# VectorE's order in an attention step: scaling the older unit's probabilities ahead of the newest unit's row maxima

## The chip, the cores and the metric

The kernel runs on one core of a Trainium2 chip. The metric is the device time of one execution in microseconds (us). A core has the engines TensorE (PE: matmuls, and PEld, its weight loads), VectorE (DVE), ScalarE (ACT), GpSimd (POOL) and SyncE (SP). Each has its own queue of instructions, which it takes in order; they wait for each other by semaphores.

## The reference

Two networks run one after the other on 256 tokens of width 1024. The first is a block of causal attention (a softmax with forgetting for 8 heads, a stick-breaking one for 8), attention to a memory of 256 rows (4 heads), and a mixture of 16 experts. The second has two layers on 256 latent and 256 context tokens; each layer has a mixer (A: attention with a sink value, B: a convolution, C: attention by the difference of two softmaxes, D: attention with a positional bias) and a feed-forward part. What matters here is the softmax of the attentions:

```python
s = jnp.einsum('bqhmd,bkhmd->bhmqk', q, k).astype(jnp.float32) * (C_QK_DIM ** -0.5)
p = jax.nn.softmax(s, axis=-1)
w = (p[:, :, 0] - lam * p[:, :, 1]).astype(v.dtype)
return jnp.einsum('bhqk,bkhd->bqhd', w, v)
```

These are the C heads; the others have one softmax for each head.

## The kernel before

All engines' programs are written out by hand. Attention is cut into units: a unit is one block of 128 queries of two heads (or of one C head, with its two softmaxes, or of one cross head). There are four runs of units: `fox_units` (forgetting, 8), `cross_units` (8), `mix_units[0]` (32: first 16 for the context tokens with 256 keys, in the order 8 C, 4 A, 4 D, then 16 for the latent tokens with 512 keys in the same order) and `mix_units[1]` (16, latent, 512 keys). Each run is a pipeline of steps i on three engines:

- TensorE (`pe_attention`): the scores of unit i (L1307, and L1312 for masks and biases), the transposes of the scaled probabilities of unit i-2 (L1324, they wait for `probs_ready`), the product with the values for unit i-3 (L1341), then a fill: work of other parts (`pe_ada` L913, or pieces planned for the step).
- ScalarE (`act_attention`): the exponentials of unit i (L1354, two of them, each with a sum by row; L1357 for the sink), which wait for `negmax_ready` of unit i and, since there are four probability buffers, for the transposes of two units before; then the copies of the transposed probabilities of unit i-2 (L1366), the group's output, and a fill.
- VectorE (`dve_attention`): the negated row maxima of unit i over both of its score banks (L1382, for A also L1385 and L1386 with the sink), which wait for `scores_ready`; the low part of a finished group's output (L1392, `xn_lo`); the scaling of unit i-1, which waits for `exp_ready` of its last exponential: the sink's sum (L1399, A alone), the reciprocal (L1400), and either one multiplication for each head (L1404) or, in C, L1408 and L1410; then a fill: pieces of the layer norm or of a norm (L1179 to L1182, L1638, L1678, L1706, L1713), or w_lo (L791), which splits a weight tile of the next matmul.

Score banks and probability buffers are rings of four (three for cross), so TensorE may be two units ahead. What VectorE does is one queue: an instruction that waits holds all that stand behind it.

Of the kernel before, what the change touches and what calls it, by code (L numbers as in the profile page):

```python
# [7 lines left out]
F32 = mybir.dt.float32  # L8
# [3 lines left out]
ALU = mybir.AluOpType  # L12
AX = mybir.AxisListType
# [3 lines left out]
D = 1024  # L17
# [230 lines left out]
def mixer_program(nc, a, out, counts):  # L248
# [6 lines left out]
    high_slot, high_before, n, held = {}, {}, 0, {}  # L255
    for name in split_names:
        if name[0] in ("gate", "up", "down"):
            slot, n = ("gate", "up", "down").index(name[0]) if name != ("down", EXPERTS - 1) else 0, 1
        else:
            slot, n = n % HIGH_SLOTS, n + 1  # L260
# [24 lines left out]
    with ExitStack() as ctx:  # L285
# [3 lines left out]
        def signal(name):  # L289
            return Signal(ctx, nc, name, counts)  # L290
# [65 lines left out]
        nmax = lambda s, n=1: small[:, s % 8:s % 8 + n]  # L356
        rsum = lambda s, n=1: small[:, 8 + s % 8:8 + s % 8 + n]
        rinv = lambda s, n=1: small[:, 16 + s % 8:16 + s % 8 + n]
        esink = lambda s, n=1: small[:, 24 + s % 8:24 + s % 8 + n]
        bf = small[0:F_ROWS, 32:33]  # L360
        sink = small[:, 40:48]
        nsink = small[:, 48:56]
# [33 lines left out]
        act_out = signal("act_out")  # L396
        dve_out = signal("dve_out")
# [38 lines left out]
        scores_ready = signal("scores_ready")  # L436
        negmax_ready = signal("negmax_ready")
# [75 lines left out]
        def scores(qk, nk, extra=()):  # L513
            return dict(qk=qk, nk=nk, extra=extra)
# [7 lines left out]
        def group(name, banks=1):  # L522
            groups[name] = dict(bank=group_no[0] % banks, no=group_no[0], banks=banks)
            group_no[0] += 1
            return groups[name]
# [8 lines left out]
        for h in range(0, FOX_H, 2):  # L534
            if h % 4 == 0:
                g = group(("fox", h // 4))
            for t in range(ST):
                nk = (t + 1) * P
                subs, parts = [], []
# [8 lines left out]
        for h in range(X_HEADS):  # L548
            g = group(("cross", h), 2)
            for t in range(ST):  # L550
                s = scores([(xq[:, 2 * h + c, t * P:(t + 1) * P], xk[:, 2 * h + c, :]) for c in range(2)], S)
# [4 lines left out]
        for l in range(LAYERS):  # L556
            for stream in MIX_STREAMS[l]:
                lo = stream * S
                nk = 2 * S - lo
                blocks = range(lo // P, 4)  # L560
                qt = lambda t: slice(lo + t * P, lo + (t + 1) * P)
                g = group(("C", l, stream))
                for h in range(0, 4, 2):
                    for t in range(ST):
                        waiting = []
                        for x in (h, h + 1):
                            subs = []
                            for m in range(2):
# [5 lines left out]
                                                     group=("C", l, stream), last=x == 3 and t == 1))  # L574
                g = group(("A", l, stream))
                for pair in ((0, 3), (1, 2)):
                    for t in range(ST):
                        subs, parts = [], []
                        for i, h in enumerate(pair):
                            kv = slice((h // 2) * HD, (h // 2) * HD + HD)  # L580
                            extra = []
                            if stream == 0:
# [5 lines left out]
                                                 last=pair == (1, 2) and t == 1,  # L588
                                                 sink=slice(l * 4 + pair[0], l * 4 + pair[1] + 1, step)))
                g = group(("D", l, stream))  # L590
                for h in range(0, 4, 2):
                    for t in range(ST):
                        subs, parts = [], []
                        for x in (h, h + 1):
                            extra = []
                            if stream == 0:
# [4 lines left out]
                                                 last=h == 2 and t == 1))  # L601
# [20 lines left out]
        score_bank = lambda unit, s: bank[4 + s % score_ring(unit)]  # L622
        score_pair = lambda s, nk: score_banks[:, (s % 4) * 512:(s % 4) * 512 + 1024].rearrange("p (m k) -> p m k", m=2)[:, :, 0:nk]
# [750 lines left out]
        def dve_attention(dve, units, fill=lambda i: None):  # L1374
            own = Step(dve, dve_step)
            for i in range(len(units) + 4):
                if i < len(units):
                    unit = units[i]
                    s0, n, nk = unit["s"][0], len(unit["subs"]), unit["subs"][0]["nk"]
                    dve.wait_ge(*scores_ready.at(unit["u"]))  # L1380
                    src = score_pair(s0, nk) if n == 2 else score_bank(unit, s0)[:, 0:nk]
                    ins = dve.tensor_reduce(nmax(s0, n), src, AX.X, ALU.max, negate=True)  # L1382
                    if "sink" in unit:
                        own.ready(ins)
                        own.ready(dve.tensor_tensor(nmax(s0, n), nmax(s0, n), nsink[:, unit["sink"]], ALU.min))  # L1385
                        ins = dve.tensor_tensor(esink(s0, n), nmax(s0, n), sink[:, unit["sink"]], ALU.add)  # L1386
                    ins.then_inc(*negmax_ready.mark(unit["u"]))
                if i >= 4 and units[i - 4]["last"] and units[i - 4]["group"][0] in ("cross", "A", "D"):
                    g = units[i - 4]["group"]
                    dve.wait_ge(*act_out.at(("group", g)))  # L1390
                    hi, lo, o = group_target(g)
                    dve.tensor_tensor(lo, o, hi.bitcast(F32), ALU.subtract).then_inc(*dve_out.mark(("group", g)))  # L1392
                if 1 <= i < len(units) + 1:
                    unit = units[i - 1]
                    nk = unit["subs"][0]["nk"]
                    s0, n = unit["s"][0], len(unit["subs"])
                    dve.wait_ge(*exp_ready.at(unit["s"][-1]))
                    if "sink" in unit:
                        own.ready(dve.tensor_tensor(rsum(s0, n), rsum(s0, n), esink(s0, n), ALU.add))  # L1399
                    own.ready(dve.reciprocal(rinv(s0, n), rsum(s0, n)))  # L1400
                    for p in unit["parts"]:
                        s = p["s"]
                        if p["lam"] is None:
                            dve.tensor_scalar(prob(s)[:, 0:nk], prob(s)[:, 0:nk], rinv(s), None, ALU.mult)\  # L1404
                               .then_inc(*probs_ready.mark(p["p"]))
                        else:
                            l = p["lam"]
                            own.ready(dve.tensor_scalar(prob(s + 1)[:, 0:nk], prob(s + 1)[:, 0:nk], rinv(s + 1),  # L1408
                                                        lam[:, l:l + 1], ALU.mult, ALU.mult))
                            dve.scalar_tensor_tensor(out=prob(s)[:, 0:nk], in0=prob(s)[:, 0:nk], scalar=rinv(s),  # L1410
                                                     in1=prob(s + 1)[:, 0:nk], op0=ALU.mult, op1=ALU.add)\
                               .then_inc(*probs_ready.mark(p["p"]))
                if i < len(units) + 3:
                    fill(i)

        def group_target(g):
            o = bank[groups[g]["bank"]][:, :].rearrange("p (c t) -> p c t", c=2)
            if g[0] == "cross":
                c0, t0 = 2 * g[1], 0
            else:  # L1420
                c0, t0 = {"A": 0, "D": 6}[g[0]], g[2] * S
            return xn_hi[:, c0:c0 + 2, t0:t0 + S], xn_lo[:, c0:c0 + 2, t0:t0 + S], o
# [1625 lines left out]
        def _(dve):  # L3048
# [55 lines left out]
            own.ready(dve.tensor_scalar(final_w, final_w, EPS, 1.0 / D, ALU.add, ALU.mult))  # L3104
            dve_router_weights(dve)
            dve_attention(dve, fox_units, lambda i: dve_ada(dve, ada_planned("fox", i - 2)))
            dve_stick(dve)
            dve_feed(dve, ("xkv", 0))
# [32 lines left out]
            def cross_fill(dve, i):  # L3141
# [3 lines left out]
                if i >= 7:  # L3145
                    dve_feed(dve, ("xo", 0), (i - 7) // 2)

            dve_attention(dve, cross_units, lambda i: cross_fill(dve, i))
            dve_feed(dve, ("xo", 0), 1)
            for j in range(4):  # L3150
# [49 lines left out]
            for l in range(LAYERS):  # L3200
# [4 lines left out]
                for place, j in enumerate(W2_ORDER):  # L3205
# [6 lines left out]
                    if place == CONV_FROM - 1:  # L3212
                        dve_glu(dve, l)
                    dve_taps(dve, l, place)
                dve_attention(dve, mix_units[l], lambda i: mix_fill(dve, l, i))
                finish_plan(l, "dve", dve)
                amps(l, 1)
# [66 lines left out]
```

## Time and profile before

| | us |
|---|---|
| three runs, median (lowest to highest) | 1577.53 (1575.12 to 1580.93) |
| the profiled execution, its own time | 1573.64 |
| its span, first to last instruction | 1571.9 |

The span is what the profile shows; 1.74 us lie around it. Engine busy times in it are in the first group of rows below. In the rows of a timeline the columns are: start (us from the span's start), length (us), engine, line, operation, what it writes and reads, how many; in brackets how long the engine was idle just before, and what ended that.

### The profile page before, as it was taken

How to read it: one execution, taken by the hardware profiler on the slowest of the kernel's cores; microseconds unless marked ns; L12 is line 12 of the kernel's file. 1: busy time of each engine (PE TensorE's matmuls, PEld its weight loads, DVE VectorE, ACT ScalarE, POOL GpSimd, SP SyncE). 2: the span in 40 equal slices, each digit the busy share in tenths (PEclk: the TensorE clock that was granted, in tenths of full speed). 3: DMA queues.
4: the chain of work that ended last, by engine and by line, in shares of the span. 5: the costliest groups of instructions: out<-in, count | busy, mean ns of one | idle time of the engine just before them, and what ended most of it. 6: DMA issues, size and time to landing. Idle time of an engine off the chain costs nothing.

```text
span 1571.9 us, 23568 instructions
## 1 busy us (share of the span) xinstructions
PE 1505.8 (96%) x9883; PEld 1272.2 (81%) x9883; DVE 891.0 (57%) x1249; ACT 709.5 (45%) x1069; POOL 134.1 (9%) x157
## 2 busy tenths in 40 slices
PE   7999999999999999988999999999998998999998
PEld 6986997868887788646778888888778966899998
DVE  5633656567776769778263342342257858555554
ACT  5526653346665454567333212222236447443434
POOL 3002000010000136201100000000003400000000
PEclk9999999999999999899999999999999999999999
DMA  9478558599998252501524232332263350555552
GB/s 308 139 250 258 163 186 271 168 288 275 275 298 283 73 186 81 161 1 6 129 81 132 83 108 89 99 108 74 94 181 108 108 161 1 162 182 173 183 174 68
DMA packets 228945, 242.28 MB, mean 154 GB/s; under 512 B 13096, under 2 KB 222472, under 8 KB 228712
## 3 DMA queue, kind: packets, MB, share of 16 engines
q1 hardware_dynamic: 226704, 238.19, 47.3%
q0 software_dynamic: 1600, 2.37, 2.3%
q8 instruction: 78, 1.28, 0.4%
q10 hardware_dynamic: 536, 0.22, 0.1%
q14 instruction: 27, 0.22, 0.0%
HBM read 239.71 MB, written 1.05 MB: 153 GB/s over the span
## 4 chain that ended last, share of the span: by engine, by line
PE 86%; DVE 8%; ACT 4%; issue 2%; DMA 1%; ACTq 0%; DVEq 0%; SPq 0%
PE bank L802 19%; PE bank L804 19%; PE bank L803 19%; PE score_banks L1307 2%; PE bank L1964 2%; PE bank L1971 2%; PE bank L1341 2%; PE bank L1967 2%; DVE small L1382 1%; PE bank L878 1%; PE score_banks L913 1%; PE bank L1324 1%; PE bank L879 1%; PE bank L880 1%; DVE w_lo L791 1%
## 5 line engine op out<-in xcount | busy, mean ns | idle before, releaser
L791 DVE TENSOR_TENSOR w_lo<-raw,w_hi 128x2048 fp32r<-128x2048 f32 (+1 forms) x144 | 331.0, 2299 | 213.5 <-ACT w_hi L779 212.5
L802 PE MATMUL bank<-xn_hi,w_hi 128*128 128x256 f32 (+1 forms) x1232 | 406.4, 330 | 7.1 <-issue 4.2
L804 PE MATMUL bank<-xn_hi,w_lo 128*128 128x256 f32 (+1 forms) x1232 | 403.7, 328 | 0.0
L803 PE MATMUL bank<-xn_lo,w_hi 128*128 128x256 f32 (+1 forms) x1232 | 403.6, 328 | 0.0
L779 ACT ACTIVATE w_hi<-raw 128x2048 fp32r<-128x2048 f32 (+1 forms) x144 | 271.7, 1887 | 128.2 <-PE bank L804 96.1
L802 PEld LDWEIGHTS bank<-xn_hi,w_hi 128*128 128x128 f32 x1232 | 234.6, 190 | 29.3 <-issue 6.6
L804 PEld LDWEIGHTS bank<-xn_hi,w_lo 128*128 128x128 f32 x1232 | 234.6, 190 | 20.2
L803 PEld LDWEIGHTS bank<-xn_lo,w_hi 128*128 128x128 f32 x1232 | 234.6, 190 | 20.1
L802 PE MATMUL bank<-hid_hi,w_hi 128*128 128x256 f32 (+1 forms) x416 | 137.7, 331 | 2.6 <-DVE hid_lo L1876 1.9
L803 PE MATMUL bank<-hid_lo,w_hi 128*128 128x256 f32 (+1 forms) x416 | 136.4, 328 | 0.0
L804 PE MATMUL bank<-hid_hi,w_lo 128*128 128x256 f32 (+1 forms) x416 | 136.4, 328 | 0.0
L1811 DVE SCALAR_TENSOR_TENSOR xT<-bank,mod,xT 128x256 f32<-128x256 f32 x96 | 40.6, 478 | 122.1 <-PE bank L804 115.9
L1382 DVE TENSOR_REDUCE small<-score_banks 128x2 f32<-128x1024 f32 (+3 forms) x64 | 58.0, 906 | 74.8 <-PE score_banks L1307 38.5
L1354 ACT ACTIVATE work<-score_banks,small 128x512 f32<-128x512 f32 (+2 forms) x120 | 68.8, 578 | 69.4 <-DVE small L1382 52.4
L1794 ACT ACTIVATE proj<-bank 128x512 f32<-128x512 f32 (+1 forms) x60 | 31.4, 558 | 132.3 <-PE bank L804 116.7
L802 PEld LDWEIGHTS bank<-hid_hi,w_hi 128*128 128x128 f32 x416 | 79.0, 190 | 11.8 <-DVE hid_lo L1876 3.1
L804 PEld LDWEIGHTS bank<-hid_hi,w_lo 128*128 128x128 f32 x416 | 79.0, 190 | 6.9
L803 PEld LDWEIGHTS bank<-hid_lo,w_hi 128*128 128x128 f32 x416 | 79.0, 190 | 6.8
L1870 ACT ACTIVATE hid_hi<-work 128x1024 fp32r<-128x1024 f32 (+1 forms) x22 | 18.7, 849 | 141.7 <-DVE work L1886 141.7
L1591 POOL TENSOR_TENSOR proj<-proj 128x512 f32<-128x512 f32 (+1 forms) x60 | 71.1, 1186 | 62.1 <-ACT proj L1581 58.9
L802 PE MATMUL bank<-w_hi,xn_hi 128*128 128x256 f32 x256 | 73.2, 286 | 0.0
L803 PE MATMUL bank<-w_lo,xn_hi 128*128 128x256 f32 x256 | 72.4, 283 | 0.0
(450 smaller groups left out, 2502.3 us busy)
## 6 DMA issues: line engine op xcount, KB each, us to landing
raw<-in_w_ada SPq DMA_DIRECT2D x48, 1024.0 KB, 5.8
raw<-in_w_in SPq DMA_DIRECT2D x30, 1024.0 KB, 6.5
raw<-in_w_gate SPq DMA_DIRECT2D x22, 1024.0 KB, 5.4
raw<-in_w_up SPq DMA_DIRECT2D x22, 1024.0 KB, 5.4
raw<-in_w_exp_down SPq DMA_DIRECT2D x16, 1024.0 KB, 7.6
raw<-in_w_down SPq DMA_DIRECT2D x16, 1024.0 KB, 5.3
raw<-in_w_out SPq DMA_DIRECT2D x12, 1024.0 KB, 5.7
raw<-in_w_exp_up SPq DMA_DIRECT2D x12, 1024.0 KB, 9.1
```

Source lines behind the costliest of these rows:

```text
L779: act.activation(w_hi[:, high_slot[name], 0:k * cols], raw[:, raw_slot[r], 0:k * cols], ACT.Copy)\
L791: dve.tensor_tensor(w_lo[:, raw_slot[r], 0:k * cols], raw[:, raw_slot[r], 0:k * cols], w_hi[:, high_slot[name], 0:k * cols].bitcast(F32), ...
L802: pe.matmul(o, s_hi, m_hi, start=i == 0, stop=False)
L803: pe.matmul(o, s_hi, m_lo, start=False, stop=False)
L804: last = pe.matmul(o, s_lo, m_hi, start=False, stop=i == n - 1)
L1307: last = pe.matmul(score_bank(unit, s)[:, 0:sc["nk"]], q, k, start=n == 0, stop=n == len(sc["qk"]) - 1)
L1341: last = pe.matmul(o, vals[b], by_block(p["p"])[:, b, :], start=b == 0, stop=b == nb - 1)
L1354: last = act.activation(prob(s)[:, 0:nk], score_bank(unit, s)[:, 0:nk], ACT.Exp, bias=nmax(s), accum_out=rsum(s))
L1382: ins = dve.tensor_reduce(nmax(s0, n), src, AX.X, ALU.max, negate=True)
L1591: pool.tensor_tensor(acc(1), acc(1), term(l, k), ALU.add).then_inc(*term_added.mark((l, k)))
L1811: last = dve.scalar_tensor_tensor(out=x, in0=src, scalar=mod[:, name[1], g, s:s + 1], in1=x, op0=ALU.mult, op1=ALU.add)
L1964: pe.matmul(o, x_hi[:, c, :], hi, start=c == 0, stop=False, skip_group_check=True)
```

## The change

In `dve_attention` the block that scales unit i-1 is moved ahead of the block with the row maxima of unit i and ahead of the low part of the output. The fill stays last. Nothing else differs; lines 1377 to 1412 get other numbers (maxima L1382 → L1402, sink L1385 and L1386 → L1405 and L1406, low part L1392 → L1412, sink sum L1399 → L1383, reciprocal L1400 → L1384, scaling L1404 → L1388, L1408 → L1392, L1410 → L1394).

```diff
         def dve_attention(dve, units, fill=lambda i: None):
             own = Step(dve, dve_step)
             for i in range(len(units) + 4):
-                if i < len(units):
-                    unit = units[i]
-                    s0, n, nk = unit["s"][0], len(unit["subs"]), unit["subs"][0]["nk"]
-                    dve.wait_ge(*scores_ready.at(unit["u"]))
-                    src = score_pair(s0, nk) if n == 2 else score_bank(unit, s0)[:, 0:nk]
-                    ins = dve.tensor_reduce(nmax(s0, n), src, AX.X, ALU.max, negate=True)
...
-                    ins.then_inc(*negmax_ready.mark(unit["u"]))
-                if i >= 4 and units[i - 4]["last"] and units[i - 4]["group"][0] in ("cross", "A", "D"):
...
                 if 1 <= i < len(units) + 1:
                     unit = units[i - 1]
                     nk = unit["subs"][0]["nk"]
...
                             dve.scalar_tensor_tensor(out=prob(s)[:, 0:nk], in0=prob(s)[:, 0:nk], scalar=rinv(s),
                                                      in1=prob(s + 1)[:, 0:nk], op0=ALU.mult, op1=ALU.add)\
                                .then_inc(*probs_ready.mark(p["p"]))
+                if i < len(units):
+                    unit = units[i]
+                    s0, n, nk = unit["s"][0], len(unit["subs"]), unit["subs"][0]["nk"]
+                    dve.wait_ge(*scores_ready.at(unit["u"]))
...
+                    ins.then_inc(*negmax_ready.mark(unit["u"]))
+                if i >= 4 and units[i - 4]["last"] and units[i - 4]["group"][0] in ("cross", "A", "D"):
...
                 if i < len(units) + 3:
                     fill(i)
```

The rows that follow are VectorE's queue at two places. First the beginning of layer 1's mixer, C units (`small` holds maxima, sums and reciprocals, `work` the probabilities). Before:

```order
L1382 TENSOR_REDUCE small<-score_banks 128x2 x2
L1400 RECIPROCAL small<-small 128x2
L1408 TENSOR_SCALAR work<-work,small 128x512
L1410 SCALAR_TENSOR_TENSOR work<-work,small 128x512
L1382 TENSOR_REDUCE small<-score_banks 128x2
L1400 RECIPROCAL small<-small 128x2
L1408 TENSOR_SCALAR work<-work,small 128x512
L1410 SCALAR_TENSOR_TENSOR work<-work,small 128x512
L1382 TENSOR_REDUCE small<-score_banks 128x2
```

With the change:

```order
L1402 TENSOR_REDUCE small<-score_banks 128x2
L1384 RECIPROCAL small<-small 128x2
L1392 TENSOR_SCALAR work<-work,small 128x512
L1394 SCALAR_TENSOR_TENSOR work<-work,small 128x512
L1402 TENSOR_REDUCE small<-score_banks 128x2
L1384 RECIPROCAL small<-small 128x2
L1392 TENSOR_SCALAR work<-work,small 128x512
L1394 SCALAR_TENSOR_TENSOR work<-work,small 128x512
L1402 TENSOR_REDUCE small<-score_banks 128x2
```

Before, two maxima stand ahead of the first scaling, so a scaling is always one unit behind the maximum ahead of it. With the change a scaling follows the maximum of its own unit. The second place is the second A unit of layer 1, with a fill. Before:

```order
L1382 TENSOR_REDUCE small<-score_banks 128x2
L1385 TENSOR_TENSOR small<-small 128x2
L1386 TENSOR_TENSOR small<-small 128x2
L1399 TENSOR_TENSOR small<-small 128x2
L1400 RECIPROCAL small<-small 128x2
L1404 TENSOR_SCALAR work<-work,small 128x512 x2
L1179 TENSOR_TENSOR small<-small 128x2
L1180 SCALAR_TENSOR_TENSOR small<-bank,small 128x2
L1181 TENSOR_SCALAR small<-small 128x2
L1182 TENSOR_TENSOR small<-small 128x2
L791 TENSOR_TENSOR w_lo<-raw,w_hi 128x2048
L1382 TENSOR_REDUCE small<-score_banks 128x2
```

With the change:

```order
L1402 TENSOR_REDUCE small<-score_banks 128x2
L1405 TENSOR_TENSOR small<-small 128x2
L1406 TENSOR_TENSOR small<-small 128x2
L1179 TENSOR_TENSOR small<-small 128x2
L1180 SCALAR_TENSOR_TENSOR small<-bank,small 128x2
L1181 TENSOR_SCALAR small<-small 128x2
L1182 TENSOR_TENSOR small<-small 128x2
L791 TENSOR_TENSOR w_lo<-raw,w_hi 128x2048
L1383 TENSOR_TENSOR small<-small 128x2
L1384 RECIPROCAL small<-small 128x2
L1388 TENSOR_SCALAR work<-work,small 128x512 x2
L1402 TENSOR_REDUCE small<-score_banks 128x2
```

The fill stood between a scaling and the next maximum; it now stands between a unit's maximum and the scaling of that same unit.

## Rows read from the trace of the kernel before

**Rows 1.** Page, first part: busy us, share of the span, instructions.

```profile
PE 1505.8 (96%) x9883; PEld 1272.2 (81%) x9883; DVE 891.0 (57%) x1249; ACT 709.5 (45%) x1069; POOL 134.1 (9%) x157
```

**Rows 2.** TensorE's idle time before the transposes, L1324, by what ended it: us, times.

```profile
  DVE work L1410: 20.7, 21
  DVE work L1404: 12.4, 13
```

**Rows 3.** Stretches (us, length): busy time by engine, TensorE's clock, DMA.

```profile
102.00:123.00 21.00, 21.00 (x254) 13.13 (x252) 7.77 (x26) 8.89 (x39) 0.00 (x0) 1.00 1.07 347
252.00:272.00 20.00, 20.00 (x193) 13.86 (x192) 10.67 (x32) 8.91 (x25) 0.00 (x0) 1.00 1.08 345
724.00:740.00 16.00, 16.00 (x130) 11.17 (x129) 12.21 (x24) 12.20 (x30) 0.00 (x0) 1.00 0.01 1
656.00:664.00 8.00, 7.21 (x34) 3.35 (x32) 5.45 (x18) 3.80 (x17) 0.00 (x0) 0.62 0.41 128
692.00:704.00 12.00, 10.20 (x55) 6.52 (x56) 8.21 (x13) 6.34 (x17) 0.00 (x0) 0.72 0.01 1
```

**Rows 4.** Timeline of VectorE: row maxima at the bounds of parts.

```profile
643.09 0.69 DVE L1382 TENSOR_REDUCE small<-score_banks 128x2 f32<-128x512 f32 x1 [3.10 <-PE score_banks L1307]
...
659.40 0.69 DVE L1382 TENSOR_REDUCE small<-score_banks 128x2 f32<-128x512 f32 x1
...
681.26 1.23 DVE L1382 TENSOR_REDUCE small<-score_banks 128x2 f32<-128x1024 f32 x1 [0.53 <-PE score_banks L1307]
...
699.62 1.22 DVE L1382 TENSOR_REDUCE small<-score_banks 128x2 f32<-128x1024 f32 x1
...
706.02 1.22 DVE L1382 TENSOR_REDUCE small<-score_banks 128x2 f32<-128x1024 f32 x1
...
708.60 1.22 DVE L1382 TENSOR_REDUCE small<-score_banks 128x2 f32<-128x1024 f32 x1
...
740.35 1.23 DVE L1382 TENSOR_REDUCE small<-score_banks 128x2 f32<-128x1024 f32 x1 [1.12 <-PE score_banks L1312]
...
1274.08 1.23 DVE L1382 TENSOR_REDUCE small<-score_banks 128x2 f32<-128x1024 f32 x1 [12.73 <-PE score_banks L1307]
...
1298.02 1.22 DVE L1382 TENSOR_REDUCE small<-score_banks 128x2 f32<-128x1024 f32 x1
...
1324.86 1.23 DVE L1382 TENSOR_REDUCE small<-score_banks 128x2 f32<-128x1024 f32 x1 [1.76 <-PE score_banks L1312]
...
1328.88 1.23 DVE L1382 TENSOR_REDUCE small<-score_banks 128x2 f32<-128x1024 f32 x1 [1.12 <-PE score_banks L1312]
```

**Rows 5.** Timelines of ScalarE and VectorE: C units of layer 1, 512 keys.

```profile
1276.59 0.20 ACT L1354 ACTIVATION_READ_ACCUMULATOR work<-score_banks,small 128x1 f32 x1
...
1277.28 0.15 DVE L1400 RECIPROCAL small<-small 128x2 f32<-128x2 f32 x1
...
1278.72 1.22 DVE L1382 TENSOR_REDUCE small<-score_banks 128x2 f32<-128x1024 f32 x1
```

**Rows 6.** The same for the last C unit of the context, 256 keys.

```profile
657.63 0.69 DVE L1382 TENSOR_REDUCE small<-score_banks 128x2 f32<-128x512 f32 x1 [1.36 <-PE score_banks L1307]
658.24 0.16 DVE L1400 RECIPROCAL small<-small 128x2 f32<-128x2 f32 x1
...
659.18 0.20 ACT L1354 ACTIVATION_READ_ACCUMULATOR work<-score_banks,small 128x1 f32 x1
```

**Rows 7.** The same for A units of layer 1, with a fill.

```profile
1299.67 0.69 ACT L1354 ACTIVATE work<-score_banks,small 128x512 f32<-128x512 f32 x1 [1.03 <-DVE small L1386]
...
1301.01 0.20 ACT L1357 ACTIVATE small<-small 128x2 f32<-128x2 f32 x1
...
1303.67 0.15 DVE L1399 TENSOR_TENSOR small<-small 128x2 f32<-128x2 f32 x1
...
1304.86 0.16 DVE L1179 TENSOR_TENSOR small<-small 128x2 f32<-128x2 f32 x1
...
1305.53 2.29 DVE L791 TENSOR_TENSOR w_lo<-raw,w_hi 128x2048 fp32r<-128x2048 f32 x1
```

More of the change, by code:

```diff
@@ L1376, in dve_attention @@
             for i in range(len(units) + 4):
-                if i < len(units):
-                    unit = units[i]
-                    s0, n, nk = unit["s"][0], len(unit["subs"]), unit["subs"][0]["nk"]
-                    dve.wait_ge(*scores_ready.at(unit["u"]))
-                    src = score_pair(s0, nk) if n == 2 else score_bank(unit, s0)[:, 0:nk]
-                    ins = dve.tensor_reduce(nmax(s0, n), src, AX.X, ALU.max, negate=True)
[L1383 to L1386, printed above, removed]
-                    ins.then_inc(*negmax_ready.mark(unit["u"]))
-                if i >= 4 and units[i - 4]["last"] and units[i - 4]["group"][0] in ("cross", "A", "D"):
[L1389 to L1392, printed above, removed]
                 if 1 <= i < len(units) + 1:
@@ L1412, in dve_attention @@
                                .then_inc(*probs_ready.mark(p["p"]))
+                if i < len(units):
+                    unit = units[i]
+                    s0, n, nk = unit["s"][0], len(unit["subs"]), unit["subs"][0]["nk"]
+                    dve.wait_ge(*scores_ready.at(unit["u"]))
+                    src = score_pair(s0, nk) if n == 2 else score_bank(unit, s0)[:, 0:nk]
+                    ins = dve.tensor_reduce(nmax(s0, n), src, AX.X, ALU.max, negate=True)
+                    if "sink" in unit:
+                        own.ready(ins)
+                        own.ready(dve.tensor_tensor(nmax(s0, n), nmax(s0, n), nsink[:, unit["sink"]], ALU.min))
+                        ins = dve.tensor_tensor(esink(s0, n), nmax(s0, n), sink[:, unit["sink"]], ALU.add)
+                    ins.then_inc(*negmax_ready.mark(unit["u"]))
+                if i >= 4 and units[i - 4]["last"] and units[i - 4]["group"][0] in ("cross", "A", "D"):
+                    g = units[i - 4]["group"]
+                    dve.wait_ge(*act_out.at(("group", g)))
+                    hi, lo, o = group_target(g)
+                    dve.tensor_tensor(lo, o, hi.bitcast(F32), ALU.subtract).then_inc(*dve_out.mark(("group", g)))
                 if i < len(units) + 3:
```

## The prediction

> **What bounds the kernel now.** The page's first part says TensorE is busy for 96% of the span, VectorE for little over half [rows 1]. So a reordering on VectorE costs or gives time only where TensorE waits for it, and the change touches four stretches: 8 units of the forgetting attention, 8 of the cross attention, 32 in the mixer of layer 0, 16 in that of layer 1. The stretches by window come next. In the first two TensorE is busy all the time (21.00 of 21.00 us, 20.00 of 20.00); so it is in layer 0's late A and D units (16.00 of 16.00). The granted clock is below 1 in the C and context parts of layer 0 (0.62, 0.72) [rows 3]. Last come the starts of the row maxima at the bounds of the parts: a step's length is the distance of two maxima [rows 4]. C units of layer 1 take (1298.02 - 1274.08) / 8 = 2.99 us each, the context's C units (659.40 - 643.09) / 8 = 2.04.
>
> TensorE does wait for the scaled probabilities: 20.7 us in 21 waits for the C units' second scaling, 12.4 us in 13 for the plain one [rows 2]. These 33.1 us are what the change aims at, and the most it could give back.
>
> **What the change moves.** No instruction is added or removed; in step i the order max(i), [low part], scale(i-1), fill becomes scale(i-1), max(i), [low part], fill. VectorE's queue is in order, and scale(i-1) waits for both exponentials of unit i-1 on ScalarE, which in turn wait for max(i-1). Before, VectorE has max(i) to do while ScalarE works on unit i-1. After, max(i) is queued behind the wait, and with it ScalarE's exponentials of unit i, TensorE's transposes behind those, and the output copies that stand behind the exponentials on ScalarE. A step can then never be shorter than the loop max → exponentials → scale → next max; only a fill of VectorE fits in under the exponentials. That loop can be laid out from rows, and compared with the pace of each part today.
>
> *C units, 512 keys.* From the start of a maximum (1274.08) to the end of its exponentials (1276.59 + 0.20) 2.71 us; from the reciprocal (1277.28) through both scalings to the next maximum (1278.72) 1.44 us [rows 4, 5]. For the wake-up of VectorE between them I take 0.05, an estimate between 0 and 0.1: the trace before hardly shows VectorE waiting for ScalarE here, and both ends together move the sum by 2 us. Loop: 2.71 + 0.05 + 1.44 = **4.20 us**.
>
> *C units, 256 keys.* 657.63 to 659.18 + 0.20 is 1.75; 658.24 to 659.40 is 1.16 [rows 4, 6]. Loop: **2.96 us**.
>
> *A units, 512 keys.* 1298.02 to 1301.01 + 0.20 is 3.19; 1303.67 to 1304.86 is 1.19 [rows 4, 7]. Loop: **4.43 us**, 0.23 above that of C. For A with 256 keys I add the same to 2.96: **3.2 us**.
>
> *D units, 512 keys.* No sink operation and no second scaling; the loop is below that of C, and a plain scaling is 1.19 less the sink's addition, about 1.0: 2.71 + 0.05 + 1.0 = **3.8 us**. TensorE's own step there is 1328.88 - 1324.86 = 4.02 [rows 4], with no idle time [rows 3]. So D stays bound by TensorE.
>
> Now the parts, loop against today's pace.
>
> Layer 0, context, C: 8 x 2.96 = 23.7 against 16.3 today: **+7.4**.
>
> Layer 0, context, A and D: today 681.26 - 659.40 = 21.86 for 8, or 2.73 each. A rises to 3.2; D's loop is below today's pace (2.96 less the second scaling), so it stays: 4 x 3.2 + 4 x 2.73 = 23.7: **+1.9**.
>
> Layer 0, latent, C: today 27.34. One step of it (699.62 to 706.02, 6.40 us) holds a fill in which VectorE waits for TensorE's mean of the convolution. After, that fill starts behind max(i), and TensorE's mean stands behind a product that needs a copy behind ScalarE's exponentials; by these it comes some 1.6 us after the scaling could have started. I put this step at 4.2 + 1.6 = 5.8, between 4.2 (hidden) and 6.4 (as now). 7 x 4.20 + 5.8 = 35.2: **+7.9**.
>
> Layer 0, latent, A and D to the last maximum: today 740.35 - 708.60 = 31.75. After: three A loops of 4.43, one of 4.43 with the fill of four small operations and w_lo, which runs from 1304.86 to 1307.82 today [rows 7]; it starts 1.6 behind the maximum and ends 4.6 behind it, where the scaling would be due at 3.2: +1.3. Then three D steps, one with w_lo at 4.02 + 1.2: 17.7 + 1.3 + 13.3 = 32.3: **+0.5**. Layer 1, the same 32.3 against 1328.88 - 1298.02 = 30.86: **+1.4**.
>
> Layer 1, C: 8 x 4.20, and +0.4 for the convolution's step, where the means have half the columns: 34.0 against 23.94: **+10.1**.
>
> The end of each mixer: behind the last maximum two scalings and a w_lo stand today, after it one; about 1.0 each comes out of the tail: **-2.0**.
>
> The forgetting and the cross attention: TensorE is busy throughout [rows 3], the loops there are those of units with at most 256 keys and no second scaling, below 2.96, and the stretches of 21.00 and 20.00 us hold seven and six units, about 3 us each. **0**; without that cover they would cost 0.9 a unit (2.96 less 2.04), 14 us for the 16, which the high end holds in part.
>
> Sum: 7.4 + 1.9 + 7.9 + 0.5 + 1.4 + 10.1 - 2.0 = **+27.2 us**. Nothing later can take it back, as far as the first page shows: TensorE is the bound behind both mixers. On the profiled execution's own 1573.64 us (1571.9 of span) that is 1600.8; the median of the three runs is 3.9 above it, 1577.53, and on it the sum gives 1604.7. I predict **1605 us**.
>
> The 33.1 us of waits don't go on top as a gain: the transposes of unit i-1 are asked for only after the scores of unit i+1, and by the loop's pace they wait no longer for the scaling but TensorE waits just as long for the exponentials and copies behind the later maxima.
>
> **The clock.** In 12 us around the C units TensorE has a mean clock of 0.72, so about 6.7 of them at 1.2 GHz; in 8 us of the context's C units 0.62, about 6.1 at 1.2 GHz; both stretches have idle time in them, the full ones run at 1.00 (2.4 GHz) [rows 3]. After the change TensorE has more idle time in every C step. There the longer loop leaves room for slower matmuls. In the 16 latent A and D steps it isn't: a quarter of their 64 us of work at 1.2 GHz is +16. The Trainium skill (TensorE: Matmul & The Clock Gate, section on HAM oscillation) says that idle gaps between bursts of matmuls bring the clock to half and the next burst then begins slow. By that rule the result would be nearer to 1621 than to 1605; the trace agrees for the C parts, while the A and D units behind them run at 1.00 although idle time precedes them.
>
> **Rivals.**
> 1. The loop as above, 1605 us, own range 1592 to 1613 (the convolution's step 4.2 to 6.4, tails 0 to -2, the w_lo fills hidden or not, 2 to 4 us for the hand-laid D parts, and the 3.9 us between the profile and the median): chance 0.78.
> 2. The loop, and the slow clock reaching into the A and D steps: 1605 + 16 = 1621: chance 0.10. For it: two slow stretches of today lie in the parts that get more idle time. Against it: 724 to 740 at 1.00.
> 3. No change: the loop is hidden, because TensorE's pace and ScalarE's own order already cost as much as 4.2 us per C unit in the steps that end last. 1578 us. For it: in the forgetting, the cross and the D units it is so. Against it: paces of 2.04 and 2.99 in C. Chance 0.06.
> 4. The other side: the scaling leaves VectorE one maximum earlier (1.2 us with 512 keys), and each of the 34 waits of TensorE shrinks by it; two thirds of 33.1 gives -22, 1556 us. It decides if the exponentials end before the next scores do, that is if TensorE's distance of two scores exceeds the loop. For it: [rows 2]. Against it: distances of 2.04 and 2.99 against loops of 2.96 and 4.20. Chance 0.06.
>
> **Numbers.** Three runs of this kernel differ by a few us, so about 0.5% (8 us) is what a measurement can tell from no change. Faster: case 4 and nothing else, 0.06. Same: case 3, 0.06. Slower: cases 1 and 2, 0.88. The range of 1588 to 1618 leaves out cases 3 and 4, the far part of case 2 and the ends of case 1, together about 2 in 10.
>
> **What would show it.** In the changed trace the maxima of layer 1's C units should stand 4.2 us apart (one some 0.4 more), those of the context's C units 3.0, D units of both layers 4.0. VectorE's reciprocals or sink additions should wait for ScalarE's exponentials in nearly every mixer step, and the waits of the maxima for the scores should go to nearly nothing there. TensorE's waits for the scalings should shrink, and its waits for ScalarE's copies and exponentials grow. Layer 0's mixer should be longer by some 16 us, layer 1's by some 10, the rest unchanged. If the maxima of the C units stay near 3 us apart, the loop is wrong and cases 3 or 4 hold; if A and D steps reach 6 us or more at a clock below 1, it is case 2.

## The result and the profile after

| | before | after |
|---|---|---|
| median (lowest to highest), us | 1576.97 (1575.12 to 1580.93) | 1609.49 (1605.43 to 1611.21) |
| profiled execution, its own time | 1573.64 | 1610.0 |
| span | 1571.9 | 1608.3 |
| mean granted TensorE clock | 0.987 | 0.965 |

Four runs of each on one chip give a ratio of 1.0214, with a 95% interval of 1.0186 to 1.0241: the changed order is slower, by 32.5 us between the medians.

The first part of the page of the changed kernel answers to [rows 1]; columns as there.

```profile
PE 1536.0 (96%) x9883; PEld 1287.5 (80%) x9883; DVE 894.0 (56%) x1249; ACT 708.8 (44%) x1069; POOL 133.4 (8%) x157
```

The counts of instructions are the same, and VectorE, ScalarE and GpSimd are as busy as before to within 3 us. TensorE is busy for 30 us more with the same 9883 matmuls, and its share stays 96%. Read by itself this line would say that TensorE got more to do. What it got is a slower clock, while the steps were paced by others.

TensorE's idle time before the transposes L1324, in the changed kernel (us, times; L1394 and L1388 are the scalings that were L1410 and L1404):

```profile
  issue: 29.7, 29
  DVE work L1394: 8.3, 11
  ACT prob_turned L1366: 6.6, 8
  ACT work L1366: 5.2, 5
  DVE work L1388: 1.7, 3
```

The other rows of the same view in the kernel before:

```profile
  issue: 10.3, 17
  ACT work L1366: 4.5, 3
  ACT prob_turned L1366: 2.8, 6
```

The waits at which the change aims fell from 33.1 us in 34 waits [rows 2] to 10.0 us in 14. The time grew all the same. The waits for ScalarE's copies grew from 7.3 us to 11.8, and what the profile puts down to nothing ("issue") from 10.3 to 29.7; what these were spent on isn't to be read here. All rows of the view together are 50.7 us before and 51.5 after. So by this view TensorE sat idle ahead of its transposes as long as before; what has changed is what the profile puts that time down to. That the transposes themselves are now asked for later, this view doesn't show. In the list of all waits, those that grew most are ScalarE's for the maxima and VectorE's for the exponentials (changed kernel; us, times, the longest):

```profile
ACT work L1354 <- DVE small L1402: 76.4, 46, 2.7
DVE small L1384 <- ACT work L1354: 46.7, 41, 1.6
DVE small L1383 <- ACT small L1357: 12.3, 10, 1.6
```

The first stood at 52.4 us before, and VectorE's wait for the exponentials at 0.5 us, once. ScalarE waits for VectorE and VectorE for ScalarE, which is the loop. One turn of it, in layer 1's C units with 512 keys, from the timelines of ScalarE and VectorE of the changed kernel (it answers to [rows 5]):

```profile
1297.56 1.23 DVE L1402 TENSOR_REDUCE small<-score_banks 128x2 f32<-128x1024 f32 x1 [12.73 <-PE score_banks L1307]
...
1300.07 0.20 ACT L1354 ACTIVATION_READ_ACCUMULATOR work<-score_banks,small 128x1 f32 x1
...
1300.30 0.17 DVE L1384 RECIPROCAL small<-small 128x2 f32<-128x2 f32 x1 [1.51 <-ACT work L1354]
1300.50 0.55 DVE L1392 TENSOR_SCALAR work<-work,small 128x512 f32<-128x512 f32 x1
1301.08 0.75 DVE L1394 SCALAR_TENSOR_TENSOR work<-work,small 128x512 f32<-128x512 f32 x1
1301.75 1.22 DVE L1402 TENSOR_REDUCE small<-score_banks 128x2 f32<-128x1024 f32 x1
```

From one maximum to the next 4.19 us. The exponentials end 2.71 us behind the start of the maximum (1300.27), the reciprocal starts 0.03 later, and 1.45 us after that the next maximum starts, without waiting for anything: its scores (TensorE, at 1298.44, 1.13 us long) had ended 2.2 us before. The prediction had 2.71 + 0.05 + 1.44.

The maxima at the bounds of the parts, from VectorE's timeline of the changed kernel, answer to [rows 4]:

```profile
645.40 0.69 DVE L1402 TENSOR_REDUCE small<-score_banks 128x2 f32<-128x512 f32 x1 [3.12 <-PE score_banks L1307]
...
668.44 0.69 DVE L1402 TENSOR_REDUCE small<-score_banks 128x2 f32<-128x512 f32 x1
...
691.87 1.23 DVE L1402 TENSOR_REDUCE small<-score_banks 128x2 f32<-128x1024 f32 x1 [0.53 <-PE score_banks L1307]
...
727.42 1.22 DVE L1402 TENSOR_REDUCE small<-score_banks 128x2 f32<-128x1024 f32 x1
...
734.33 1.23 DVE L1402 TENSOR_REDUCE small<-score_banks 128x2 f32<-128x1024 f32 x1 [2.42 <-PE score_banks L1312]
...
762.09 1.23 DVE L1402 TENSOR_REDUCE small<-score_banks 128x2 f32<-128x1024 f32 x1 [0.20 <-PE score_banks L1312]
...
1333.01 1.22 DVE L1402 TENSOR_REDUCE small<-score_banks 128x2 f32<-128x1024 f32 x1
...
1365.73 1.22 DVE L1402 TENSOR_REDUCE small<-score_banks 128x2 f32<-128x1024 f32 x1 [0.20 <-PE score_banks L1312]
```

Their differences (layer 1 begins at 1297.56) against those of before give the account:

| part | before | after | change | predicted |
|---|---|---|---|---|
| layer 0, context, C | 16.31 | 23.04 | +6.7 | +7.4 |
| layer 0, context, A and D | 21.86 | 23.43 | +1.6 | +1.9 |
| layer 0, latent, C | 27.34 | 35.55 | +8.2 | +7.9 |
| layer 0, latent, A and D | 31.75 | 34.67 | +2.9 | +0.5 |
| layer 1, C | 23.94 | 35.45 | +11.5 | +10.1 |
| layer 1, A and D | 30.86 | 32.72 | +1.9 | +1.4 |
| behind the last maximum, both layers | | | -1.0 | -2.0 |
| sum | | | +31.8 | +27.2 |

The last row but one is 0.5 in layer 0 (from the last maximum to the first matmul behind the mixer 9.38 before, 8.90 after) and 0.5 in layer 1 (from the last maximum to the end of the span 243.0 before, 242.6 after). Between the two profiled executions lie 36.4 us, more than the 31.8 and more than the medians' 32.5. The rest lies where nothing of the mixers stands: layer 0's first maximum comes 2.3 us later, and the stretch between the mixers is some 2 us longer. Over the kernels below, but for the one with the scaling two units behind, the first maximum lies between 642.0 and 648.3, and the stretch between the mixers (first maximum of layer 1 less last of layer 0; 533.73 before) is 534.2 to 537.2, whatever their mixers do; the profiled execution of before is one of the quick ones, 3.3 us below its median. So I don't put these 4 us down to the change. The rows of the table move by themselves too: in the kernel below that has the new order in the forgetting and cross units alone, whose mixers are those of before, layer 0's latent C part took 28.94 us and layer 1's mixer 57.8 (54.8 before). A row that changed by less than 2 us says little by itself.

Where the sum is too small the clock is involved. Stretches of the changed kernel by window (columns as in [rows 3]):

```profile
692.00:716.00 24.00, 20.72 (x92) 9.91 (x90) 15.73 (x25) 12.21 (x33) 0.00 (x0) 0.64 0.01 1
...
728.00:736.00 8.00, 8.00 (x34) 5.40 (x32) 3.77 (x11) 4.31 (x10) 0.00 (x0) 0.50 0.00 0
...
1308.00:1324.00 16.00, 13.98 (x64) 7.36 (x58) 10.46 (x17) 7.19 (x19) 0.00 (x0) 0.50 0.34 111
```

From 728 to 736, the first A units of the latent tokens, TensorE is busy all the time at 0.50 of its clock, 1.2 GHz. Its timeline there shows what that does to a step:

```profile
726.48 1.98 PE L1341 MATMUL bank<-work,proj 128*64 128x128 f32 x16 [2.44 <-ACT work L1366]
728.38 3.58 PE L1689 MATMUL bank<-cst,proj 128*128 128x1 f32 x16
731.89 2.08 PE L1307 MATMUL score_banks<-proj 64*128 64x512 f32 x4
```

L1341 is the product with the values, L1689 the mean of the squares for the convolution's norm, L1307 the scores. The same kinds of matmul in the kernel before, at full clock:

```profile
717.99 1.09 PE L1341 MATMUL bank<-prob_turned,proj 128*64 128x128 f32 x16
...
720.10 1.13 PE L1307 MATMUL score_banks<-proj 64*128 64x512 f32 x4
```

The product takes 1.98 us for 1.09, the scores 2.08 for 1.13. The maximum of the second A unit waits 2.42 us for these scores and comes 6.91 us after the first. The loop would have let it come after 4.4.

### The profile page after: what moved, and what is told of

It reads as the page before. It is cut to its first block, busy times and chain, and to the rows that moved or that the text cites. A ratio compares the mean times of both kernels' runs of the same rounds, so it can differ in the third digit from the quotient of the medians.

```text
span 1608.3 us, 23568 instructions
## 1 busy us (share of the span) xinstructions
PE 1536.0 (96%) x9883; PEld 1287.5 (80%) x9883; DVE 894.0 (56%) x1249; ACT 708.8 (44%) x1069; POOL 133.4 (8%) x157
## 4 chain that ended last, share of the span: by engine, by line
PE 82%; DVE 8%; ACT 5%; issue 2%; DMA 2%; ACTq 0%; DVEq 0%; SPq 0%
PE bank L802 19%; PE bank L803 18%; PE bank L804 18%; PE bank L1341 2%; PE bank L1964 2%; PE score_banks L1307 2%; PE bank L1971 2%; DVE small L1402 2%; ACT work L1354 2%; DMA raw<-in_w_exp_up 1%; PE bank L1324 1%; PE bank L878 1%; PE score_banks L913 1%; PE bank L879 1%; PE bank L1967 1%
## 5 line engine op out<-in xcount | busy, mean ns | idle before, releaser
L1402 DVE TENSOR_REDUCE small<-score_banks 128x2 f32<-128x1024 f32 (+3 forms) x64 | 57.8, 904 | 42.9 <-PE score_banks L1307 22.1
L1307 PE MATMUL score_banks<-proj 64*128 64x512 f32 (+5 forms) x256 | 76.1, 637 | 1.9 <-DVE proj L1821 0.9
```

The lines of the kernel that those rows point to most:

```text
L1307: last = pe.matmul(score_bank(unit, s)[:, 0:sc["nk"]], q, k, start=n == 0, stop=n == len(sc["qk"]) - 1)
```

## The experiments

Each kernel was timed in turn with the kernel before. "Loop" is the theory of the prediction: the scaling waits for ScalarE, and the next maximum stands behind it. "First A step" is the distance of the maxima of the first two A units of the latent tokens.

**Which units cost.** The next three give the new order to some kinds of unit only; `scaling(i)` is the moved block. The second has `("C",)` in the first line, the third `("A", "D")`:

```diff
+            first = ("fox", "cross")
+            for i in range(len(units) + 4):
+                early = units[min(i, len(units) - 1)]["group"][0] in first
+                if early:
+                    scaling(i)
...
+                if not early:
+                    scaling(i)
```

Forgetting and cross units alone:

> The new order in the forgetting and the cross units alone, the old order in both mixers. Loop theory: TensorE's steps there are longer than the loop of maximum, exponentials and scaling, so nothing changes: 1577 us, within 4. Rival (the 5 us by which the mixture of experts and the feed-forward parts are longer in the changed kernel's trace come from an earlier change of order): 1580 to 1582.

1575.59 us, ratio 0.9992 (0.9973 to 1.0010). The two blocks cost nothing, as their full TensorE promised [rows 3], and nothing that happens in them slows the mixers.

C units alone:

> The new order in the mixers' steps with a C unit alone. Loop theory: C steps of 4.18 us with 512 keys and 2.83 with 256, as in the changed kernel, so nearly all of the cost: 1577 + 26 = 1603 us (1598 to 1608). Rival (the cost is spread over all steps in proportion to their number, 24 of 48 mixer steps): 1593 us or less.

1606.54 us, ratio 1.0172 (1.0132 to 1.0211). The C steps stand at 4.18 and 2.82 us, as in the changed kernel: C units make most of the loss. The first A steps are 9.84 and 8.17 us in layers 0 and 1, since there the orders change over and the step ahead of them is only 1.13 long; the two together are 10.97 and 9.30, against 11.09 and 8.59 in the changed kernel.

A and D units alone:

> The new order in the mixers' steps with an A or D unit alone. Loop theory: only A with 256 keys and A with 512 keys have a loop above the pace, some 0.5 us each, D and the tails give 1 to 2 back: 1577 + 2 = 1579 us (1575 to 1584). Rival (cost in proportion to the number of steps): 1593 us. Slow-clock theory (the A steps of layer 0 are long in the changed kernel because TensorE comes out of the C steps at 1.2 GHz): here they are not, the step between the first two A units of layer 0 is 4.4 to 5 us, not 6.9.

1584.52 us, ratio 1.0041 (1.0023 to 1.0060), half a us above what was expected. The first A step of layer 0 is 4.41 here, not 6.91: behind C units in the old order TensorE's clock is at 1.00 from 716 to 740, and the loop alone decides. What was missed is in the context, 27.13 us against 21.86 before: its first D steps take 4.67, 3.25 and 3.30, where TensorE's clock falls to 0.67 (668 to 692). The last C step of each part has the loop's length here (2.83, 4.18 and 4.19), because the scaling of the last C unit now stands ahead of the first A unit's maximum; in the kernel with C units alone it is as short as 0.78 and 1.13. The losses of the three kernels, -0.0008, 0.0172 and 0.0041, add up to 0.0205 of the 0.0214.

**Taking the wait out of the loop.** The scaling stays ahead of the maxima, but of the unit two back, so that the exponentials it needs are long done:

```diff
-                if 1 <= i < len(units) + 1:
-                    unit = units[i - 1]
+                if 2 <= i < len(units) + 2:
+                    unit = units[i - 2]
```

> The scaling still stands ahead of the maxima in each step, but it is that of the unit two back, whose exponentials are long done. Loop theory: what costs is the wait for the newest exponentials, not the place; with it gone a C step of 512 keys is bound by VectorE's own 2.7 us or by TensorE, so 1577 us or a little below in the C parts, and up to 4 us more at the ends of the mixers, where a scaling now stands behind w_lo: 1570 to 1582 us. Rival (the place: each maximum is late by the scaling ahead of it, 1.4 us in C with 512 keys and 1.2 with 256): 1600 us or more, as the changed kernel.

1591.63 us, ratio 1.0082 (1.0054 to 1.0109). The C parts are back near those of before: 16.31, 28.75 and 24.91 us against 16.31, 27.34 and 23.94. So it isn't the place ahead of the maxima that costs there, it is the wait that stands ahead of them. But the time didn't come back to that of before, as was expected: the latent A and D parts got longer, 35.26 and 34.41. The reason stands in VectorE's and TensorE's timelines of this kernel:

```profile
724.30 2.29 DVE L791 TENSOR_TENSOR w_lo<-raw,w_hi 128x2048 fp32r<-128x2048 f32 x1
...
726.89 0.88 DVE L1388 TENSOR_SCALAR work<-work,small 128x512 f32<-128x512 f32 x2
```

```profile
727.43 1.97 PE L1324 MATMUL bank<-cst,work 128*128 128x128 f32 x8 [3.65 <-DVE work L1388]
```

TensorE needs the probabilities, and their scaling now stands behind the fill w_lo. It idles 3.65 us, and its transposes then run 1.97 us for 1.04 at full clock (740.15 in the kernel before). At the end of the cross attention a wait of 1.66 us for a scaling (at 274.53) has come too, and the clock from 272 to 284 is 0.69 where it was 1.00; layer 0 starts at 650.19.

**Is the step the loop's sum?** If it is, 1.2 us more on VectorE lengthens a C step when it lies in the loop, and is hidden when it lies under the exponentials. One reduction of the maxima's size is added in each C step but the first of a run, its result unused: once directly ahead of the maximum (L1399), once directly behind it (L1410 in the other kernel).

```diff
+                if 1 <= i < len(units) and units[i]["group"][0] == "C":
+                    nk = units[i]["subs"][0]["nk"]
+                    dve.tensor_reduce(small[:, 58:60], nsink[:, 0:2].unsqueeze(2).broadcast_to([P, 2, nk]), AX.X, ALU.max)
```

Behind the maximum:

> The changed kernel, with one more reduction on VectorE (of a constant, over as many elements as the maxima, about 1.1 us with 512 keys and 0.6 with 256; its result is not used) in each C step but the first of a run, right behind the maxima, where VectorE now waits for the exponentials. Loop theory: it lies under the exponentials (VectorE idles 1.5 and 1.1 us there), so only the two steps with the convolution's fill grow, by 1.1 each, and those with a low part a little: 1609 + 3 = 1612 us (1608 to 1615). Rival (VectorE's queue is simply full, each operation on it costs its length): 22 steps, + 20 us, 1629.

1610.33 us, ratio 1.0221 (1.0194 to 1.0248): hidden. VectorE's timeline in layer 1:

```profile
1306.92 1.22 DVE L1402 TENSOR_REDUCE small<-score_banks 128x2 f32<-128x1024 f32 x1
1308.05 1.21 DVE L1410 TENSOR_REDUCE small<-small 128x2 f32<-128x1024 f32 x1
1309.65 0.17 DVE L1384 RECIPROCAL small<-small 128x2 f32<-128x2 f32 x1 [0.39 <-ACT work L1354]
...
1311.10 1.22 DVE L1402 TENSOR_REDUCE small<-score_banks 128x2 f32<-128x1024 f32 x1
```

The step is still 4.18. The wait for the exponentials has shrunk from 1.51 to 0.39. Of the two steps with the convolution's fill, which were expected to grow, layer 0's did (6.26 to 7.37) and layer 1's did not (6.02); the first A step was 5.86 in turn.

Ahead of the maximum:

> The same extra reduction in the same steps, but between the scaling and the maxima. Loop theory: it is a part of the loop now, and each C step with 512 keys grows by its length, 4.18 to about 5.3, each with 256 keys 2.83 to 3.4: 15 x 1.1 + 7 x 0.6 = 20.7 us, 1630 us (1626 to 1634). Rival (not the loop but something else sets the steps, TensorE or ScalarE): less than 10 us, as behind the maxima.

1626.12 us, ratio 1.0323 (1.0295 to 1.0351). VectorE's timeline:

```profile
1311.34 1.21 DVE L1399 TENSOR_REDUCE small<-small 128x2 f32<-128x1024 f32 x1
1312.47 1.22 DVE L1405 TENSOR_REDUCE small<-score_banks 128x2 f32<-128x1024 f32 x1
1315.20 0.17 DVE L1384 RECIPROCAL small<-small 128x2 f32<-128x2 f32 x1 [1.51 <-ACT work L1354]
...
1317.78 1.21 DVE L1405 TENSOR_REDUCE small<-score_banks 128x2 f32<-128x1024 f32 x1
```

The step is 5.31, longer by the 1.13 us that lie between the start of the reduction and that of the maximum behind it, and the wait is 1.51 as in the changed kernel. With 256 keys the step went from 2.82 to 3.42. The same operation makes the kernel 15.8 us slower ahead of the maximum (1626.12) than behind it (1610.33), and behind it the ratio is that of the changed kernel within the noise. Together with the kernel of two units back this shows the loop as the cause in the C steps.

**TensorE's share.** All scores of the C units are computed twice into the same bank, in the changed kernel and in the one before:

```diff
+                            if unit["group"][0] == "C":
+                                pe.matmul(score_bank(unit, s)[:, 0:sc["nk"]], q, k, start=True, stop=True)
```

Changed kernel:

> The changed kernel, with the score matmuls of each C unit of the mixers done twice (the second writes the same scores over the first): some 1.06 us more work for TensorE in each 512-key C step, 0.6 in each 256-key one. Loop theory: the C steps stay at 4.18 and about 2.83 to 2.95 us, since the work lies beside the loop; with the slow-clock theory on top, TensorE is busier, stays at 2.4 GHz longer, and the steps that TensorE bounds shrink: the convolution's steps from 6.3 and 6.0 to 5 to 5.8, the first A step of layer 0 from 6.9 to 4.4 to 5.5: 1609 - 4 = 1605 us (1602 to 1609). Rival (TensorE's work is on the path in these steps): 24 steps by 0.6 to 1.06, 1629 us.

1613.37 us, ratio 1.0250 (1.0221 to 1.0278), above the range expected and far below the rival's. This one doesn't decide. Of the context's eight C steps seven didn't move, and of the sixteen latent ones ten stayed at 4.18 or 4.19; but four rose to between 4.8 and 5.6, and the steps with the convolution to 7.33 and 7.00. In the two of 4.8 in layer 0 the maximum waits 0.5 us for scores that TensorE computes at half clock (2.08 us and 1.92 for 1.13 and 1.03), so with twice the scores TensorE does set some steps. In turn the clock from 692 to 716 rose from 0.64 to 0.78, and the first A step fell to 4.94. Two effects of opposite sign are mixed in one time.

Kernel before:

> The kernel before, with the score matmuls of each C unit of the mixers done twice, as in the run that did so to the changed kernel (there + 4 us, the 256-key steps unmoved at 2.83). Loop theory: in the old order the steps of C are bound by a cycle through TensorE (scores, maxima, scaling, transposes), so the added 0.6 to 1.06 us are on the path: 24 steps, some 10 to 20 us, 1577 + 15 = 1592 us, and the 256-key C steps grow from 2.04 to 2.5 or more. Rival (VectorE alone bounds C steps in either order): less than 5 us.

1581.61 us, ratio 1.0035 (1.0016 to 1.0053), far less than expected. Windows of this kernel:

```profile
692.00:704.00 12.00, 10.86 (x71) 5.61 (x72) 10.20 (x17) 7.58 (x20) 0.00 (x0) 1.00 0.00 0
1288.00:1296.00 8.00, 7.95 (x64) 4.21 (x58) 6.11 (x11) 4.59 (x12) 0.00 (x0) 1.00 0.64 213
```

and of the kernel before, the second stretch (the first is in [rows 3], at 0.72):

```profile
1288.00:1296.00 8.00, 7.80 (x46) 4.77 (x45) 5.64 (x11) 4.50 (x11) 0.00 (x0) 0.79 0.20 60
```

With more matmuls TensorE ran all three C parts at 2.4 GHz throughout (1.00 from 643 to 660, 682 to 709 and 1278 to 1305; about 0.86, 0.88 and 0.93 before). Layer 0's latent C part takes 27.33 us, as before, with twice the scores; the context's grew from 16.31 to 17.13 and layer 1's from 23.94 to 26.65. The expectation had left the clock where it was. Whether the old order's C steps are bound through TensorE or by VectorE alone, the rival's view, stays open: the two effects can't be parted here.

**Is it the clock that makes the first A step 6.91?** In the changed kernel only the scores of the last C and the first A unit of the latent tokens are computed twice, which puts matmuls into the idle time just ahead:

```diff
+                            near = units[i - 1]["group"][0] + unit["group"][0] + units[min(i + 1, len(units) - 1)]["group"][0]
+                            if near in ("CCA", "CAA") and sc["nk"] == 512:
+                                pe.matmul(score_bank(unit, s)[:, 0:sc["nk"]], q, k, start=True, stop=True, skip_group_check=True)
```

> The changed kernel, with the score matmuls of the last C unit and of the first A unit of the latent tokens done twice, in both layers: some 1.1 us of more work twice, where TensorE idles 2.4 us in layer 0 (before the product with the values of C units). Slow-clock theory: TensorE stays at 2.4 GHz there, and the first A step of layer 0 shrinks from 6.91 to 4.4 to 5.5 us although TensorE has more to do: 1609 - 2 = 1607 us. Rival (the length of that step is TensorE's work behind a late copy, whatever its clock): the step stays or grows to 8, 1610 to 1612 us.

1605.81 us, ratio 1.0178 (1.0154 to 1.0201). TensorE's timeline of this kernel (three lines are added ahead, so L1307, L1341 and L1689 are L1310, L1344 and L1692):

```profile
725.32 1.03 PE L1310 MATMUL score_banks<-proj 64*128 64x512 f32 x4
...
727.78 1.09 PE L1344 MATMUL bank<-work,proj 128*64 128x128 f32 x16 [0.76 <-ACT work L1369]
728.81 1.95 PE L1692 MATMUL bank<-cst,proj 128*128 128x1 f32 x16
730.68 2.08 PE L1310 MATMUL score_banks<-proj 64*128 64x512 f32 x4
```

and VectorE's, the maxima of the first two A units:

```profile
728.73 1.22 DVE L1405 TENSOR_REDUCE small<-score_banks 128x2 f32<-128x1024 f32 x1
...
733.14 1.22 DVE L1405 TENSOR_REDUCE small<-score_banks 128x2 f32<-128x1024 f32 x1
```

The idle time is 0.76 us for 2.44, the product takes 1.09 for 1.98, the mean of the squares 1.95 for 3.58, and the step 4.41, the loop's length, although TensorE has more to do. The first A step was 6.91 in two of the profiled kernels with the new order in all units and nothing added on TensorE, 5.86 in the third, where the product ran at full clock (1.09) and only the mean of the squares behind it was slow (3.41). The clock from 728 to 740 is 0.86, in the changed kernel 0.65. The time fell by 3.7 us between medians; the intervals of the two ratios overlap a little, so it is the steps that show it. That these matmuls at 1.2 GHz make the step long is read from their lengths; that the added matmuls, and not chance, kept the clock up rests on one profiled execution here and one with all scores doubled (4.94) against three without. In layer 1 the convolution's step was 4.94, for 6.03; that may be scatter, since it was 4.90 too in the kernel with C units alone, which doubles nothing; what the difference consists of stands in the next section.

**Is there a version that gains?** D units have no second scaling, and TensorE sets their pace. The new order for forgetting, cross and D units (the first diff, with "D" in `first`):

> The new order in the forgetting and the cross units and in the D steps of the mixers, with the ends of the mixers; the old order in the C and A steps. Loop theory: the loop is below TensorE's step there, and at each mixer's end one scaling stands ahead of the last w_lo: 1577 - 1.5 = 1575.5 us (1573 to 1579), which a measurement can hardly tell from no change. Rival (the new order costs in D too, as the steps of 3.3 to 4.7 us of the context's D units in the run with A and D units alone suggest, if these are not TensorE's slow clock): 1581 to 1584.

1577.59 us, ratio 1.0013 (0.9999 to 1.0028). No gain. Three of the context's D steps are 2.50 here, so the 3.25 to 4.67 with A and D units alone don't come from the order in D. None of the kernels tried is faster than before by more than its measurement can tell.

## Why the prediction was right, and where its sizes were off

**The loop.** The argument held step by step. C steps: 4.20 predicted, 4.18 measured; 2.96 and 2.82 with 256 keys. A steps: 4.43 and 4.41; 3.2 and 3.18. D steps with 512 keys stayed with TensorE at 4.02, as before. With the reduction put in it and beside it, and with the wait removed, the loop is shown to set the C steps. D steps with 256 keys were put at the pace of before, 2.73; three came at 2.50 and the last, with its successor of 512 keys, at 3.19, together 0.2 us less. The 0.05 us that the prediction took for VectorE's wake-up is 0.03 in the rows above.

**The w_lo fill.** A step with it was put at 4.43 + 1.3 = 5.73 and took 5.60 and 5.59.

**The covered blocks.** Zero was predicted for the forgetting and the cross attention, and zero was measured. The 14 us that their cover was said to be worth stayed hidden.

**The waits of [rows 2].** They did shrink, by 23 us, and this returned nothing: the idle time ahead of the transposes as a whole did not (50.7 us to 51.5). Rival 4 had taken them for the price of the scaling's place. That its condition, TensorE's distance of two scores above the loop, fails in the C units was said, and the maxima there wait for scores only at the first unit of a part (at 645.40, 691.87 and 1297.56). Rival 3 falls with the C steps.

**What was mis-sized: the clock.** The sum was 27.2 and the mixers gave 31.8. Three terms were too small by 5.3 us; the others make up 0.7 of that.
- Layer 0's latent A and D, +0.5 predicted and +2.9 measured: 2.5 us of it are the first A step, 6.91 for 4.41, with TensorE at 1.2 GHz. This is rival 2 in part. It was priced at 16 us, as if a quarter of all A and D units ran slow, and it took two of the 16 steps. The second is in layer 1, from the last A maximum (1347.42) to the first D maximum: 5.27 us for the loop's 4.41, behind a product at 1.2 GHz. TensorE's and VectorE's rows there:

```profile
1348.24 1.97 PE L1341 MATMUL bank<-work 128*64 128x128 f32 x16
...
1352.69 1.23 DVE L1402 TENSOR_REDUCE small<-score_banks 128x2 f32<-128x1024 f32 x1 [0.78 <-PE score_banks L1312]
```

- The steps with the convolution, 5.8 predicted and 6.26 measured in layer 0, 4.6 and 6.03 in layer 1. In layer 1 the whole stretch from 1308 to 1324 is at 0.50. The kernel with the gap filled, where this step is 4.94, shows what the clock costs in it. The convolution's means, in the changed kernel and then in that one:

```profile
1324.66 2.08 PE L1673 MATMUL bank<-proj,cst 128*128 128x256 f32 x4
```

```profile
1324.78 1.13 PE L1676 MATMUL bank<-proj,cst 128*128 128x256 f32 x4
```

  The product ahead of them takes 1.98 us in the first and 1.84 in the second. Both differences together are 1.09 us, as much as that of the steps. So the low clock makes this part of the step; why it lasted longer in one execution than in the other is open.
- The tails, -2.0 predicted and -1.0 measured. About half of the scaling that left the tail came out of the time; what took the other half wasn't tried.

The prediction said that the longer loop leaves room for slower matmuls. In plain C steps it does, at 0.64 and 0.50 they are still 4.18. It doesn't where a step holds other matmuls in its chain. The Trainium skill (TensorE: Matmul & The Clock Gate, section on HAM oscillation) says that idle gaps bring the clock to half and that the next burst begins slow. This case's trace agrees for the first A step, where a gap of 2.44 us stands ahead of matmuls at 1.2 GHz, and where filling it gave 2.4 GHz to the next two groups. It doesn't agree everywhere: in the kernel with A and D units alone a gap of 2.69 us (before 726.60) stands ahead of a product at 1.09 us, full clock. A gap alone doesn't tell what the next matmuls will run at. By itself the rule gave 1621 us, and the runs lie near the 1605 of the loop: the late D units ran at 4.02 us, at TensorE's full clock.

## What to carry to other kernels

In an in-order queue, an instruction that waits for a consumer of the last result must not stand ahead of the producer of the next one: it closes a loop, and the step becomes the loop's sum, whatever each engine's busy share says. Lay that sum out from rows, from the start of one producer to its next, and compare it with each stage's pace; where another engine's pace is longer, the order costs nothing, and it gives nothing either. A wait that shrinks is no gain until the idle time ahead of that work has shrunk as a whole, under all its names, and until one has seen when the work was asked for.

## What was not expected of the hardware

More matmuls went with a shorter step. Twice 1.1 us of scores added around an idle gap took the step behind it from 6.91 to 4.41 us, because the matmuls there ran at full clock (the product 1.09 us for 1.98). In the kernel before, doubling all scores of 24 C units cost 5.5 us between medians, while the granted clock of the stretches around rose from 0.72 and 0.79 to 1.00. In the other direction TensorE stayed at 0.50 from 1308 to 1324 although it was busy for 13.98 of these 16.00 us: at the low clock it looks nearly full, and the busy share alone doesn't tell that from real load. The clock there was 1.00 until 1306, and no idle gap in TensorE's timeline of the 8 us before was longer than 0.45 us.
